# A float32 transformer block on one core: split weights of w_down placed 48 words on, products ahead of the first tile, another order of the first tile and of the first loads

**Profiler page.** One profiled execution on the slowest core, in us unless ns is written; L12 is line 12 of the kernel. 1 busy time (PEld: TensorE's weight loads), 2 busy tenths in 40 slices (PEclk: granted clock), 3 DMA queues, 4 the chain that ended last, 5 costly groups with the idle time before them and its releaser, 6 DMA issues.

```text
span 1923.5 us, 34492 instructions
## 1 busy us (share of the span) xinstructions
PE 1905.1 (99%) x15098; PEld 1835.3 (95%) x15098; DVE 1166.1 (61%) x1381; ACT 964.3 (50%) x1213; POOL 0.2 (0%) x4
## 2 busy tenths in 40 slices
PE   8999999999999999999999999999999999999997
PEld 8999999999999999999999999999988899998886
DVE  6777767766766756555556555775544445554544
ACT  6777755654344544444444445555444445444442
POOL 0000000000000000000000000000000000000000
PEclk9999999999999999999999999999999999999999
DMA  8566566666645666666665656576666566665553
GB/s 270 176 195 190 186 215 184 200 187 185 181 137 161 197 192 196 196 193 193 194 193 184 207 193 193 161 222 177 189 194 193 190 193 191 197 195 189 194 189 130
DMA packets 191606, 365.62 MB, mean 190 GB/s; under 512 B 11320, under 2 KB 17760, under 8 KB 191328
## 3 DMA queue, kind: packets, MB, share of 16 engines
q1 hardware_dynamic: 189728, 360.59, 61.1%
q10 hardware_dynamic: 1728, 2.83, 0.4%
HBM read 361.27 MB, written 2.11 MB: 189 GB/s over the span
## 4 chain that ended last, share of the span: by engine, by line
PE 99%; DVE 0%; DMA 0%; issue 0%; ACT 0%; DVEq 0%; ACTq 0%
PE acc L1960 93%; PE misc L1960 6%; DMA vec<-in_vec 0%; PE misc L2284 0%; PE misc L2261 0%; DVE y L1812 0%; ACT w_hi L820 0%; DVE tmp L1812 0%; DVE y L1767 0%; ACT u_hi L828 0%; DVE squares L1360 0%; DVE w_lo L1311 0%; DVE tmp L1800 0%; DVEq L510 0%; DVE u_hi L1508 0%
## 5 line engine op out<-in xcount | busy, mean ns | idle before, releaser
L1311 DVE TENSOR_TENSOR w_lo<-stage,w_hi 128x1024 fp32r<-128x1024 f32 (+1 forms) x681 | 827.7, 1221 | 678.3 <-ACT w_hi L820 677.5
L820 ACT ACTIVATE w_hi<-stage 128x1024 fp32r<-128x1024 f32 (+1 forms) x681 | 715.2, 1057 | 778.8 <-PE acc L1960 743.4
L1960 PE MATMUL acc<-u_hi,w_hi 128*128 128x256 f32 x3056 | 849.2, 278 | 7.5 <-DVE w_lo L1311 7.1
L1960 PE MATMUL acc<-u_hi,w_lo 128*128 128x256 f32 x3056 | 846.1, 277 | 0.0
L1960 PE MATMUL acc<-u_lo,w_hi 128*128 128x256 f32 x3056 | 845.3, 277 | 0.0
L1960 PEld LDWEIGHTS acc<-u_hi,w_hi 128*128 128x128 f32 x3056 | 574.7, 188 | 10.6 <-DVE w_lo L1311 7.1
L1960 PEld LDWEIGHTS acc<-u_hi,w_lo 128*128 128x128 f32 x3056 | 574.8, 188 | 0.0
L1960 PEld LDWEIGHTS acc<-u_lo,w_hi 128*128 128x128 f32 x3056 | 573.6, 188 | 0.0
L1960 PE MATMUL acc<-w_hi,hid_lo 128*128 128x512 f32 x512 | 201.7, 394 | 0.0
L1960 PE MATMUL acc<-w_lo,hid_hi 128*128 128x512 f32 x512 | 200.7, 392 | 0.0
L1960 PE MATMUL acc<-w_hi,hid_hi 128*128 128x512 f32 x512 | 198.7, 388 | 0.0
(11 more groups left out here) (269 smaller groups left out, 2081.5 us busy)
## 6 DMA issues: line engine op xcount, KB each, us to landing
stage<-in_w_up SPq DMA_DIRECT2D x128, 512.0 KB, 3.8
stage<-in_w_down SPq DMA_DIRECT2D x128, 512.0 KB, 4.5
stage<-in_w_in SPq DMA_DIRECT2D x104, 512.0 KB, 3.6
stage<-in_w_gate SPq DMA_DIRECT2D x96, 512.0 KB, 3.8
stage<-in_a_in SPq DMA_DIRECT2D x63, 512.0 KB, 4.3
stage<-in_w_branch SPq DMA_DIRECT2D x48, 512.0 KB, 4.5
stage<-in_a_out SPq DMA_DIRECT2D x32, 512.0 KB, 4.2
stage<-in_ple_gate SPq DMA_DIRECT2D x32, 512.0 KB, 4.7
```

The costliest lines, as they stand in the source:

```text
L820: e.activation(w_hi[:, buf, a:b], stage[:, slot, a:b], ACT.Copy).then_inc(w_hi_made.up(n, h), 1)
L1311: e.tensor_tensor(w_lo[:, buf, a:b], stage[:, slot, a:b], as32(w_hi[:, buf, a:b]), ALU.subtract).then_inc(w_lo_made.up(n, h), 1)
L1960: return e.matmul(o_, lhs, rhs, start=start, stop=stop, skip_group_check=True)
```

**Starting point.**

- median of 3 runs: 1926.78 us (1926.69 to 1927.05)
- profiled execution: 1925.28 us, span 1923.5 us
- TensorE busy: 1905.1 us, 99% of the span, 15098 products
- VectorE, ScalarE busy: 1166.1 us (61%), 964.3 us (50%)
- chain that ended last: TensorE 99%
- weights and x from HBM: 361.27 MB read, 189 GB/s over the span

**Task.**

```python
def reference(x, ...):              # x: (1, 256, 2048) float32
    h = first_block(x, ...)         # rmsnorm -> u @ a_w_in (2048 x 4096), conv, gated recurrence,
                                    # @ a_w_out, rmsnorm, sigmoid(h @ ple_gate) * (p @ ple_proj)
    return second_block(h, ...)

def second_block(x, ...):
    h = rmsnorm(x, g[0])
    proj = h @ w_in                 # pool, conv and sparse attention branches
    ...
    x = x + rmsnorm(sum(gates * up) @ w_out, g[1])
    h = rmsnorm(x, g[2])
    m = square(relu(h @ w_up)) @ w_down     # w_up: 2048 x 8192, w_down: 8192 x 2048
    return x + rmsnorm(m, g[3])
```

**Modification.** Four things are edited. Every buffer of `w_hi` and `w_lo` is 1088 words long instead of 1024, and the tiles of w_down are split to and read from word 48 of their buffer, except the last two tiles of the first half. What lies behind in memory moves by 2,048 bytes, or is moved back by as much, and `mask`, `ahead` and `gates` change places. TensorE computes 22 products of ones into an unused PSUM bank before anything else. Tile 0 is multiplied pass by pass (four products high by high, four high by low, four low by high, for either half), and both engines prepare half by half. The loads of x beyond the third go out one behind each weight tile.

```diff
+DOWN_SHIFT = 48
+WPITCH = WCOLS + 64
...
+        self.shift = DOWN_SHIFT if chunk.kind == "down" else 0
...
+BUSY_START = 22
...
+        if half == 0:
+            for tile in p.tiles[-2:]:
+                tile.shift = 0
...
-        w_hi = fixed("w_hi", [P, N_SPLIT, WCOLS], F32R)
-        w_lo = fixed("w_lo", [P, N_SPLIT, WCOLS], F32R)
+        w_hi = fixed("w_hi", [P, N_SPLIT, WPITCH], F32R)
+        w_lo = fixed("w_lo", [P, N_SPLIT, WPITCH], F32R)
...
-        o += 4160
+        o += 4160 - 2048
...
-            e.dma_start(cst[:, :], cst_in).then_inc(cst_loaded, 16)
-            for j in range(N_STAGE // 2, KT // 2):
-                load_x(j)
+            load_x(N_STAGE // 2)
             for n in range(N_STAGE, n_tiles):
                 load_tile(n)
+                j = n - N_STAGE + N_STAGE // 2 + 1
+                if j < KT // 2:
+                    load_x(j)
+                if n == N_STAGE + 1:
+                    e.dma_start(cst[:, :], cst_in).then_inc(cst_loaded, 16)
...
-                e.activation(w_hi[:, buf, a:b], stage[:, slot, a:b], ACT.Copy).then_inc(w_hi_made.up(n, h), 1)
+                e.activation(w_hi[:, buf, tile.shift + a:tile.shift + b], stage[:, slot, a:b], ACT.Copy
+                             ).then_inc(w_hi_made.up(n, h), 1)
...
-            gain1(0)
-            split_tile(0)
+            e.wait_ge(x_loaded[0], 16)
+            for h in range(2):
+                gained_hi("1", h)
+                w_hi_part(0, h)
...
+                to = slice(tile.shift + a, tile.shift + b)
+                e.tensor_tensor(w_lo[:, buf, to], stage[:, slot, a:b], as32(w_hi[:, buf, to]), ALU.subtract
+                                ).then_inc(w_lo_made.up(n, h), 1)
...
+            e.memset(as32(g_hi[:, 0, :]), 1.0).then_inc(constants_set.up("busy"), 1)
...
-            gain1(0)
-            split_tile(0)
+            for h in range(2):
+                gained_lo("1", h)
+                w_lo_part(0, h)
...
+            def first_tile(n, tile, wh, wl):
+
+                banks = acc[tile.chunk.set]
+                for kt in range(2):
+                    e.wait_ge(u_hi_made.sem, u_hi_made.at("1", kt))
+                    e.wait_ge(w_hi_made.sem, w_hi_made.at(n, kt))
+                    for nth, (w, u) in enumerate(((wh, u1_hi), (wh, u1_lo), (wl, u1_hi))):
+                        if nth == 1:
+                            e.wait_ge(u_lo_made.sem, u_lo_made.at("1", kt))
+                        elif nth == 2:
+                            weights_split(n, kt)
+                        for j in range(CHUNK // P):
+                            col = kt * CHUNK + j * P
+                            ins = matmul(banks[j // 2][:, j % 2, :], w[:, col:col + P], u[:, kt, :],
+                                         kt == nth == 0 and j % 2 == 0, False)
+                return ins
...
-                wh, wl = w_hi[:, buf, :], w_lo[:, buf, :]
-                if tile.chunk.kind == "wide":
+                wh, wl = (w[:, buf, tile.shift:tile.shift + WCOLS] for w in (w_hi, w_lo))
+                if n == 0:
+                    ins = first_tile(n, tile, wh, wl)
+                elif tile.chunk.kind == "wide":
...
+            e.wait_ge(constants_set.sem, constants_set.at("busy"))
+            for _ in range(BUSY_START):
+                matmul(misc[3][:, 0:T], g_hi[:, 0, 0:P], g_hi[:, 0, :], True, True)
             for step in steps:
```

More of the change, by code:

```diff
@@ L591, in build @@
         left = at("left", [P, T], F32, o + 2048)
-        mask = at("mask", [P, TOK_TILES, T], BF16, o + 3072)
-        ahead = at("ahead", [P, TOK_TILES, T], F32, o + 4096)
+        ahead = at("ahead", [P, TOK_TILES, T], F32, o + 3072)
+        mask = at("mask", [P, TOK_TILES, T], BF16, o + 5120)
         prob_t = [at(f"prob_t{i}", [P, 4, P], F32, o + 6144 + 2048 * i) for i in range(2)]
@@ L599, in build @@
         table = at("table", [BUCKETS, HEADS], F32, o + 9216)
-        gates = at("gates", [P, 4, T], F32, o + 14336)
+        gates = at("gates", [P, 4, T], F32, o)
         gain3_row = at("gain3_row", [P, D], F32, region_c + MLP // 2 // P * T * 4)
@@ L655, in build @@
         summed = Signal(sem("summed"), [event for event in squared.count if event[0] != "last"])
-        constants_set = Signal(sem("constants_set"), [("ones",), ("xb_pad",)])
+        constants_set = Signal(sem("constants_set"), [("busy",), ("ones",), ("xb_pad",)])
         u_hi_made = Signal(sem("u_hi_made"), [event for event in gain_events(plan) if event != ("3", 0)])
@@ L1304, in vector_program, with w_lo_part @@
             own = Chain(sem("vector_step"))
+            def w_lo_part(n, h):
+                tile, slot, buf = tiles[n], n % N_STAGE, n % N_SPLIT
+                a, b = (h * tile.cols // 2, (h + 1) * tile.cols // 2) if n == 0 else (0, tile.cols)
+                e.wait_ge(w_hi_made.sem, w_hi_made.at(n, h))
+                to = slice(tile.shift + a, tile.shift + b)
+                e.tensor_tensor(w_lo[:, buf, to], stage[:, slot, a:b], as32(w_hi[:, buf, to]), ALU.subtract
+                                ).then_inc(w_lo_made.up(n, h), 1)
             def split_tile(n):
-                tile, slot, buf = tiles[n], n % N_STAGE, n % N_SPLIT
                 for h in range(2 if n == 0 else 1):
[L1309 to L1312, removed]
+                    w_lo_part(n, h)
             def gained_lo(norm, kt):
```

**Forecast.** The prediction took TensorE to bound the kernel, by when its stream begins and how fast it runs: 1926.8 - 2.4 (start) - 1.9 (shift) = 1922.5 us, range 1905.0 to 1926.0 us.

**Effect.** Change in run time: -0.45%.

| | before | after |
|---|---|---|
| median (10 runs each) | 1926.80 us (1926.30 to 1936.61) | 1920.95 us (1919.46 to 1924.03) |
| ratio of the times | | 0.9955, 95% interval 0.9938 to 0.9972 |
| profiled execution | 1925.28 us, span 1923.5 us | 1920.98 us, span 1919.1 us |

The change makes the kernel 5.9 us faster by the medians (their ratio is 0.9970, inside the interval) and 4.3 us by the two profiled executions. The remaining 1.5 us is that the profiled execution of before is shorter than its median, and no trace shows where.

A forecast was written before the change was run, and what follows sets the result against it.

The forecast's parts named there:

- The shift, 1.9 us.: w_down's products: moving their weights 48 words saves 3.2 us or zero; unable to tell, the prediction took about half, 1.9 us.
- The larger gain it named: w_down's products: 512 columns at 2.4 GHz are 0.2133 us; removing all that excess would save 1536 x 0.015 = 23 us.
- If the place of the moving operand causes this excess.: w_down: the operand's place may explain 0.0021 us a product over two of w_up, 3.2 us in all; otherwise zero.
- The slow spell at the start is spent on the products of ones.: Kernel start: 22 products of ones, from near 1.1 us for about 4.7 us, use up the 4.6 us slow spell.
- The gap ahead of tile 1: Between tiles 0 and 1: a TensorE gap of 1 us should not bring the slow pace back.
- The stream moves up by 12.2 - 9.8 = 2.4 us.: Start: tile 1 begins once its low part is done at 9.8 us, not at 12.2 us, saving 2.4 us.
- The order of tile 0.: Tile 0, halves in turn: first high weights ready near 6.0 us against 7.1; tile ends near 8.8 us, not 12.2.
- its own bound (tile 1 waits for its low part): Start: tile 1 can't begin before its low part is done at 8.55 + 1.23 = 9.8 us.
- "The new addresses make weight reads and moving reads collide where they didn't": Strongest slower case: 1536 products lose 5 ns each, 7.7 us, ending at 1932.1 us; any slower outcome had 0.09.

**Why the prediction was right in direction and range, with two terms mis-sized.**

The main cause of the measured 5.9 us (1926.80 to 1920.95 us) is the pace of w_down's products, where the split weights that TensorE reads as the moving operand lie 48 words, 192 bytes, further on. Three products in a row took 226 + 229 + 232 = 687 ns before and 227 + 226 + 227 = 680 ns after, so each half of w_down went from 175.6 to 173.9 us, 3.3 us in all. With the shift of 48 words alone taken out of the changed kernel, both halves went back to 175.6 us. The earlier start gives 1.8 us at tile 1, of which 1.1 us are left where w_up begins, and 1.5 us no trace explains.

- **The shift, 1.9 us.** The size is the step that failed. The prediction compared one product of w_down (0.2283 us) with two of w_up (2 x 0.1131 us) and put 3.2 us on the excess if the place of the operand caused it, but counted only "about half", and half is 1.6 us and not 1.9 us. It was all of it: w_down now takes 680 / 3 = 226.7 ns a product, twice the 113.3 ns of w_up, so the wide product has no less overhead for a column here. The larger gain it named, 23 us down to 213.3 ns a product, did not come.
- **"If the place of the moving operand causes this excess."** Half right. With the split weights at their old place and the stationary hid 192 bytes below where the changed kernel has it, w_down ran at the new pace. So it is the distance between the moving weights and the stationary blocks loaded meanwhile, though no shift but 192 bytes was tried. In ten traces of nine kernels every half of w_down at the old distance took 175.6 us and every one at the new distance 173.9 us, whatever came ahead of it. What inside the chip two such reads share, no run shows.
- **The slow spell at the start is spent on the products of ones.** Right in the main. Without them tile 1 began at 11.20 us instead of 10.30 us. But the ones ran out before the slow spell did: the first four products of tile 0, from 6.11 us on, still lay 213 ns or more apart, which cost nothing as tile 1 was not ready. The gap ahead of tile 1, 0.96 us from start to start, did not bring the slow pace back. The Trainium skill ("TensorE: Matmul & The Clock Gate", section "Back-to-back issue gap") gives a distance of N / 1.2 ns for products of N columns at the low clock, an estimate of 213 ns for 256 columns; the trace agrees, with 213 to 214 ns between most starts up to 7 us, at 1.2 GHz. For 512 columns at the high clock the same section gives N / 2.4 + 2.5, or 216 ns, for a product apart from a stream, and about 131 ns in a stream of weight loads and products, as this one is; here the trace has 226.7 ns at best, which is neither, and the measurement decides.
- **The stream moves up by 12.2 - 9.8 = 2.4 us.** It moved by 12.13 - 10.30 = 1.8 us. The prediction took the split of tile 1 from the trace of before, 9.8 us. ScalarE began it at 7.92 us and not 7.46 us, behind the landing of tile 1, and VectorE finished it near 10.25 us. In the kernel with the shift in w_down's first half only, whose start is the same, ScalarE began it at 7.20 us and tile 1 went at 9.58 us, so this varies by more than half a microsecond between executions. Whether the new order of the x loads has a part in it was not tried.
- **The order of tile 0.** The prediction did not say that it was worth nothing, but its own bound (tile 1 waits for its low part) implies it: with the old order put back and the products of ones kept, the first product of tile 1 stood at 10.31 us. In that execution the last product of tile 0 started at 10.20 us and the low part of tile 1 was done at 10.18 us, so the old order had nothing to spare; it is one run, and a tile 1 ready sooner after x would give the new order some worth.
- **What the prediction left out.** The stream of products has more than one pace for the same instructions, 113.3, 118 and 120 ns for w_up's, and keeps it for as many as the 1536 products of a half. In the trace of after this cost 0.5 us in a_out; of six traces of kernels that are the same up to that stage, four have the slower pace there and two the faster, so an edit isn't needed for it. Larger sums hang on how w_down's first half hands over to w_up's second half. With all of w_down's tiles shifted that half of w_up ran at 118 ns, 181.1 us instead of 174.3 us, and the kernel took 1927.9 us; the two tiles left unshifted give that back. In later runs on two chips the kernel before took 1935.3 to 1938.4 us in 30 of 45 runs, and on one of them the changed kernel took 1920.2 to 1923.8 us in all ten. There the change is worth 1935.5 - 1921.3 = 14.2 us by the medians, and the likely reason for what exceeds 5.9 us is this pace. In the trace of a long execution of the kernel with only the second half of w_down shifted, the second half of w_up took 181.1 us and its first half 185.3 us instead of 182.4 us, 9.7 us together; the first half runs ahead of w_down, so its 2.9 us don't hang on the hand-over. For the kernel before itself no long execution was traced, so that stays inferred.
- **"The new addresses make weight reads and moving reads collide where they didn't", 5 ns a product of w_down.** Products did get slower at other addresses, but in another stage: not in w_down, but in w_up, at 4.4 ns a product where all tiles of w_down were shifted, and at 6.7 ns where its moving operand u3 was moved too. Whether reads collide, no run shows.

The sum of the prediction, 4.3 us, equals the 4.3 us between the two profiled executions by luck: the start was put 0.6 us too high, the 0.7 us that it lost up to w_up were left out, and w_down was put 1.4 us too low. By the medians the gain is 1.5 us more than the sum.

**What to carry to other kernels.**

Where TensorE is never idle, look at the distance between the starts of its products by stage and compare like with like, two products of 256 columns with one of 512. Two nanoseconds on each of 1536 products are 3.3 of the 5.9 us here, and the place of w_down's moving operand against its stationary one sets them; after such a move, read the pace of the stages behind it too, since they can be pushed into a worse one. Compare several executions as well, since the same kernel can run a stage at more than one pace. Products of ones ahead of the first tile are worth what they take off it until the next tile is held by its own load and split, 0.9 us here; a finer order of the first tile adds to it only if the next tile is ready sooner.

**What the runs showed of the hardware.**

- 192 bytes between the same two operands changed w_down's 512-column float32 products from 228.9 to 226.7 ns on average, whichever of the two is moved.
- The same 256-column products of w_up ran 113.3, 118 or 120 ns apart, each steady over the second half of w_up (174.3, 181.1, 184.5 us), with the granted clock at 1.00 in every one of these stretches. Neither the clock nor a wait in the profile tells them apart; the number of products in the stretch does (885, 852, 836 in 100 us).
- At the start the rows give a granted clock of 1.00 too, while the starts lie 213 ns apart, 256 columns at 1.2 GHz. The starts came closer than 213 ns, so at 2.4 GHz, 4.6 us after the first product in the kernel before, 5.5 us after it in the changed kernel without products of ones, and 3.6 to 5.9 us after it in the traces of kernels with them.
